# A mixer and expert kernel: each stage's end loads and splits the next stage's first weight tile

## The diff under test

Two persistent buffers, `next_high` and `next_low`, hold one split tile through all mixer stages and take the place of the first of each stage's two pairs of buffers. The stages `xt`, `ri`, `ro`, `fa`, `mg1`, `si` and `sm` load and split the first tile of the next projecting stage; that stage starts with its counters set forward. `keep_streaming` is gone from six stages (24, 32, 10, 14, 20 and 20 matmuls); it stays in `fa`. In `rc` the first gate tile is projected at the head, ahead of chunk 0's products, and every other one a chunk earlier against its recurrence, so that the last step has none. In `fp` the small projection comes after tile 0 rather than before it, and the split of the V weights comes in two halves. Some hardware loops are unrolled.

```diff
-        self.high, self.low = ([s.sb(f"{n}{b}", [P, KD, P], F32R) for b in range(2)] for n in ("w_high", "w_low"))
+        self.high, self.low = [k.next_high, s.sb("w_high", [P, KD, P], F32R)], [k.next_low, s.sb("w_low", [P, KD, P], F32R)]
...
     def start(self, eng):
-        eng.sem_inc(self.ready, 1)
+        eng.sem_inc(self.ready, 2)
+        eng.sem_inc(self.rounded, 1)
+        eng.sem_inc(self.loaded, 16)
...
 def transpose_x(nc, k):
+            @block.gpsimd
+            def _(pool):
+                pool.wait_ge(x_in[1], 16)
+                pool.dma_start(w[:, :, :], k.w_tiles[T_WA]).then_inc(w_in, 16)
+                pool.wait_ge(w_in, 16)
+                split(pool, k.next_high[:, :, :], k.next_low[:, :, :], w[:, :, :], w_rounded, 1, w_ready, w_stood)
+                pool.wait_ge(w_ready, 1)
...
 def rwkv_inputs(nc, k):
                 for i in range(RT):
                     store_v(i)
+                    if i >= RT - 2:
+                        w.load(sp, k, len(tiles), i - RT + 2, T_GATE)
...
-                keep_streaming(nc, k, ps_a[:, 0, :], 24)
...
 def rwkv_chunks(nc, k):
-                keep_streaming(nc, k, ps_m[0][:, :], 32)
...
                         if front is None:
-                            fill(back, 4 * n, 4 * n + 4)
                             continue
                         if n < 2:
                             products(front, back, n)
-                        if n == 2:
-                            fill(back, 6, 8)
-                        if n == 3:
-                            fill(back, 8, 10)
+                        if n >= 2 and back is not None:
+                            fill(front[0], 2 * n + 2, 2 * n + 4)
...
+                fill(0, 0, 16)
                 steps(pe, step)
...
 def rwkv_merge(nc, k):
+                sp.dma_start(w[:, :, :], k.w_tiles[T_FQ]).then_inc(w_in, 16)
...
+                    if i == 2:
+                        pool.wait_ge(w_in, 16)
+                        split(pool, k.next_high[:, :, :], k.next_low[:, :, :], w[:, :, :], w_rounded, 1, w_ready, w_stood)
...
 def fox_project(nc, k):
-                keep_streaming(nc, k, ps[0][:, 0, :], 10)
                 pe.sem_inc(projected, 2)
-                pe.wait_ge(small_ready, 1)
-                project_parts(nc, ps_s[0:SMALL, :, :], (high_small, low_small), x).then_inc(small_done, 1)
-                with pe.Fori(0, pairs) as i:
+                for i in range(pairs):
                     for b in range(2):
                         pe.wait_ge(parted, 2 * i + b + 1)
                         w.project(nc, k, ps[b], 2 * i + b, b).then_inc(projected, 1)
+                        if 2 * i + b == 0:
+                            pe.wait_ge(small_ready, 1)
+                            project_parts(nc, ps_s[0:SMALL, :, :], (high_small, low_small), x).then_inc(small_done, 1)
...
 def fox_attend(nc, k):
+            @block.gpsimd
+            def _(pool):
+                pool.wait_ge(loaded[1], 128)
+                pool.dma_start(w[:, :, :], k.w_tiles[T_GATE + KD]).then_inc(w_in, 16)
+                pool.wait_ge(w_in, 16)
+                split(pool, k.next_high[:, :, :], k.next_low[:, :, :], w[:, :, :], w_rounded, 1, w_ready, w_stood)
+                pool.wait_ge(w_ready, 1)
...
 def ssm_inputs(nc, k):
-                with sp.Fori(0, NCONV) as t:
+                for t in range(1, NCONV):
                     w.load(sp, k, t, t + T_XBC)
+                w.load(sp, k, NCONV, T_Z)
...
-                keep_streaming(nc, k, ps[0][:, 0, :], 14)
...
 def ssm_mix(nc, k):
-                w.load(sp, k, 0, 0, T_Z)
+                w.start(sp)
                 rows(0)
                 rows(1)
                 growth(0)
-                w.load(sp, k, 0, 1, T_Z)
                 w.load(sp, k, 1, 0, T_Z + 1)
                 w.load(sp, k, 1, 1, T_Z + 1)
...
 def merge_branch(nc, k, n, first):
-                keep_streaming(nc, k, ps_g[0][:, 0, :], 20)
...
 def merge_ssm(nc, k):
-                keep_streaming(nc, k, ps[0][:, 0, :], 20)
```

More of the change, by code:

```diff
@@ L221, with __init__ @@
     HK = KD // 2
-    def __init__(self, s, used):
+    def __init__(self, s, used, k):
         self.full = s.sb("w", [P, self.HK, P])
-        self.high, self.low = ([s.sb(f"{n}{b}", [P, KD, P], F32R) for b in range(2)] for n in ("w_high", "w_low"))
+        self.high, self.low = [k.next_high, s.sb("w_high", [P, KD, P], F32R)], [k.next_low, s.sb("w_low", [P, KD, P], F32R)]
         self.loaded, self.rounded, self.ready, self.stood = (s.sem(n) for n in (
@@ L228, in __init__, with start @@
         self.used = used
+    def start(self, eng):
+        eng.sem_inc(self.ready, 2)
+        eng.sem_inc(self.rounded, 2)
+        eng.sem_inc(self.loaded, 32)
     def load(self, eng, k, t, j, tile):
@@ L252, with __init__ @@
     HK = KD // 2
-    def __init__(self, s, used):
+    def __init__(self, s, used, k):
         self.full = s.sb("w", [P, self.HK, P])
-        self.high, self.low = ([s.sb(f"{n}{b}", [P, self.HK, P], F32R) for b in range(2)] for n in ("w_high", "w_low"))
+        self.high, self.low = ([t[:, b * self.HK:(b + 1) * self.HK, :] for b in range(2)] for t in (k.next_high, k.next_low))
         self.loaded, self.rounded, self.ready, self.stood = (s.sem(n) for n in (
@@ L259, in __init__, with start, cut @@
         self.used = used
+    def start(self, eng):
+        eng.sem_inc(self.ready, 2)
+        eng.sem_inc(self.rounded, 2)
+        eng.sem_inc(self.loaded, 32)
     def load(self, eng, k, u, tile, j):
-        if not (isinstance(u, int) and u == 0):
-            eng.wait_ge(self.ready, u)
+        eng.wait_ge(self.ready, u)
         eng.dma_start(self.full[:, :, :], k.w_tiles[bass.ds(tile, 1), :, j * self.HK:(j + 1) * self.HK, :].rearrange(
             "a p k c -> (a p) k c")).then_inc(self.loaded, 16)
-    def cut(self, pool, u, j, first=False):
-        if not first:
-            pool.wait_ge(self.used, u - 1)
+    def cut(self, pool, u, j):
+        pool.wait_ge(self.used, u - 1)
         pool.wait_ge(self.loaded, u * 16 + 16)
@@ L277, in transpose_x @@
         ps = [s.ps(f"t{b}", [P, KD, P]) for b in range(2)]
+        w = s.sb("w", [P, KD, P])
         consts_in = s.sem("consts_in")
+        w_in, w_rounded, w_stood, w_ready = (s.sem(n) for n in ("w_in", "w_rounded", "w_stood", "w_ready"))
         x_in = [s.sem(f"x_in{b}") for b in range(2)]
@@ L360, in rwkv_inputs @@
         bonus_out = s.sem("bonus_out")
-        w = HalvedWeights(s, projected)
+        w = HalvedWeights(s, projected, k)
         tiles = [T_WA, T_G] + [t + i for i in range(RT) for t in (T_K, T_R)] + [T_V + i for i in range(RT)]
@@ L402, in load @@
                     w.load(sp, k, t, j, tiles[t])
-                load(0, 0)
-                load(0, 1)
+                w.start(sp)
+                load(1, 0)
+                load(1, 1)
                 sp.dma_start(w_up[0:HD, :], k.rwkv_w_up).then_inc(up_loaded, 16)
                 sp.dma_start(w_up[HD:P, :], k.rwkv_a_up).then_inc(up_loaded, 16)
-                load(1, 0)
-                load(1, 1)
                 load(2, 0)
@@ L457, in _ @@
                 store_bonus(last)
+                sp.wait_ge(w.ready, 2 * len(tiles) + 2)
                 sp.wait_ge(inv_out, 64)
@@ L462, in _ @@
             def _(pool):
-                for t in range(len(tiles)):
+                for t in range(1, len(tiles)):
                     for j in range(2):
                         w.cut(pool, t, j)
+                for j in range(2):
+                    w.cut(pool, len(tiles), j)
                 pool.wait_ge(solved, 1)
@@ L810, in rwkv_chunks @@
         used, gate_kept, gate_out = (s.sem(n) for n in ("used", "gate_kept", "gate_out"))
-        w = UnitWeights(s, used)
+        w = UnitWeights(s, used, k)
         (z5_done, z5_copied, x5_done, x5_copied, z6_done, z6_copied, x6_done, x6_copied) = (s.sem(n) for n in (
@@ L840, in step @@
                     if front is None:
-                        w.load(sp, k, 2 * back[0], T_GATE + back[0], 0)
-                        w.load(sp, k, 2 * back[0] + 1, T_GATE + back[0], 1)
                         return
@@ L865, in step @@
                     if back is not None:
-                        w.load(sp, k, 2 * back[0], T_GATE + back[0], 0)
-                        w.load(sp, k, 2 * back[0] + 1, T_GATE + back[0], 1)
+                        for j in range(2):
+                            w.load(sp, k, 2 * c + j, T_GATE + c, j)
+                w.start(sp)
                 steps(sp, step)
@@ L872, in _, with fill @@
             def _(pe):
-                keep_streaming(nc, k, ps_m[0][:, :], 32)
                 mm = nc.tensor.matmul
                 pe.wait_ge(ready, 2)
[L877 to L880, removed]
+                def fill(c, lo, hi):
+                    first = isinstance(c, int) and c == 0
                     for n in range(lo, hi):
                         j, half, d = n // 8, n // 4 % 2, n % 4
-                        if n % 8 == 0:
```

(103 more changed lines are left out.)

6 lines of the change are left out of this document (2 added, 4 removed).

## What the kernel has to compute

```python
def hybrid_mixer(x, w_in, ...):
    proj = x @ w_in
    p_rwkv = proj[..., :OFF_FOX]
    p_fox = proj[..., OFF_FOX:OFF_SSM]
    p_ssm = proj[..., OFF_SSM:OFF_GATE]
    p_gate = proj[..., OFF_GATE:].reshape(Bsz, S, N_BRANCHES, D)
    o_r, o_f, o_m = rwkv7_mixer(p_rwkv, ...), fox_mixer(p_fox, ...), mamba2_mixer(p_ssm, ...)
    gates = jax.nn.sigmoid(p_gate + gate_bias)
    merged = (gates[:, :, 0] * (o_r @ w_br_rwkv) + gates[:, :, 1] * (o_f @ w_br_fox)
              + gates[:, :, 2] * (o_m @ w_br_ssm))
    return merged @ w_out

x = layer_norm(ALPHA * x + hybrid_mixer(...)); x = layer_norm(ALPHA * x + moe_ffn(x, ...))
```

## Where the time went without the edit

| | us |
|---|---|
| median of 3 runs (lowest, highest) | 2597.69 (2594.93, 2601.07) |
| the profiled execution, its own time | 2602.09 |
| its span in the profile | 2600.4 |
| TensorE busy in the span | 2244.8 |
| VectorE, ScalarE, GpSimd busy | 1293.9, 900.1, 560.8 |
| mean granted TensorE clock | 0.932 |

### Profiler output for the unedited kernel

The page is one execution under the profiler, slowest core; times in us unless marked ns, Lnnn a source line. Parts: engine busy times, 40 slices in busy tenths (PEclk is TensorE's granted clock), DMA queues, the critical chain, the costliest instruction groups (busy, mean ns, idle before and its releaser), DMA issues. The chain is left out here.

```text
span 2600.4 us, 31858 instructions
## 1 busy us (share of the span) xinstructions
PE 2244.8 (86%) x12096; PEld 1816.1 (70%) x12097; DVE 1293.9 (50%) x1360; ACT 900.1 (35%) x842; POOL 560.8 (22%) x405
## 2 busy tenths in 40 slices
PE   6998699988898998989969979979569999999960
PEld 5666577765587886877858758768557787787750
DVE  1567311114400564114647730335567888888846
ACT  2652111213100332111213321110237777777733
POOL 1222101112420001314535423310012222122102
PEclk9999699999999899999989989989779999999985
DMA  3244433313242332122323221122359999999946
GB/s 111 86 132 128 137 82 95 96 65 139 106 142 55 87 75 90 61 77 81 113 69 106 94 105 49 45 111 81 129 224 384 393 401 386 388 396 384 404 166 267
DMA packets 124739, 425.16 MB, mean 163 GB/s; under 512 B 33440, under 2 KB 54816, under 8 KB 111728
## 3 DMA queue, kind: packets, MB, share of 16 engines
q1 hardware_dynamic: 107072, 355.34, 38.7%
q10 hardware_dynamic: 8272, 35.65, 3.4%
q0 software_dynamic: 9312, 33.04, 3.4%
HBM read 349.86 MB, written 74.12 MB: 163 GB/s over the span
## 5 line engine op out<-in xcount | busy, mean ns | idle before, releaser
L2922 DVE TENSOR_TENSOR ex_sb_low<-landed,high 128x4096 fp32r<-128x4096 f32 x96 | 424.7, 4425 | 122.2 <-ACT high L2863 114.4
L2863 ACT CAST high<-landed 128x4096 fp32r<-128x4096 f32 x93 | 337.7, 3632 | 97.9 <-DMA landed<-exp_gate 51.4
L2779 POOL COPY ex_sb_idx<-slot_token 128x1 uint32 x32 | 70.0, 2187 | 484.6 <-PE ex_ps_x L2801 407.5
L158 PE MATMUL mg_ps_g<-x_high,mg_sb_w_high 128*128 128x512 f32 x384 | 151.8, 395 | 14.2 <-POOL mg_sb_w_low L185 9.3
L159 PE MATMUL mg_ps_g<-x_low,mg_sb_w_high 128*128 128x512 f32 x384 | 150.8, 393 | 0.0
L160 PE MATMUL mg_ps_g<-x_high,mg_sb_w_low 128*128 128x512 f32 x384 | 150.7, 392 | 0.0
L183 POOL CAST mg_sb_w_high<-mg_sb_w 128x1024 fp32r<-128x1024 f32 x24 | 24.9, 1039 | 448.2 <-DMA mg_sb_w<-w_tiles 301.1
L158 PE MATMUL ex_ps_g<-high,ex_sb_xt 128*128 128x512 f32 x256 | 106.3, 415 | 9.7 <-DVE ex_sb_xt L2917 9.5
L158 PE MATMUL ex_ps_y<-high,ex_sb_ht 128*128 128x512 f32 x256 | 104.6, 409 | 9.8 <-DVE ex_sb_ht L2934 9.8
L159 PE MATMUL ex_ps_g<-ex_sb_low,ex_sb_xt 128*128 128x512 f32 x256 | 103.0, 402 | 0.0
L160 PE MATMUL ex_ps_g<-high,ex_sb_xt 128*128 128x512 f32 x256 | 102.8, 402 | 0.0
(11 more groups left out here) (505 smaller groups left out, 5619.1 us busy)
## 6 DMA issues: line engine op xcount, KB each, us to landing
landed<-exp_gate SPq DMA_DIRECT2D x31, 2048.0 KB
landed<-exp_up SPq DMA_DIRECT2D x31, 2048.0 KB
landed<-exp_down SPq DMA_DIRECT2D x31, 2048.0 KB, 9.7
y_slots<-ex_sb_y ACTq DMA_DIRECT2D x32, 512.0 KB, 10.8
chunk_ch<-slab SPq DMA_DIRECT2D x4, 2048.0 KB
merged_d<-room SPq DMA_DIRECT2D x16, 512.0 KB, 3.0
room<-merged_d ACTq DMA_DIRECT2D x2, 4096.0 KB, 15.7
mg_sb_w<-w_tiles SPq DMA_DIRECT2D x16, 512.0 KB, 3.6
```

Of the source, the lines that this page charges most:

```text
L158: nc.tensor.matmul(out, lhs[0], rhs[0], start=start, stop=False)
L2779: nc.gpsimd.tensor_copy(idx[b][:, :], k.slot_token[:, bass.ds(e, 1)]).then_inc(idx_ready, 1)
L2863: nc.scalar.copy(high[part][:, :], k.landed[part][:, :]).then_inc(high_ready[part], 1)
L2922: nc.vector.tensor_tensor(low[part][:, :], k.landed[part][:, :], high[part][:, :], ALU.subtract).then_inc(low_ready[part], 1)
```

## A guess before measuring

Bound: after each barrier TensorE runs filler, then idles until GpSimd splits the first weight tile, 63.25 us over seven windows. Seven stage gains sum to 50 us: 2597.7 - 50 = 2548 us, range 2528 to 2568.

## On the chip

The edit saved 1.7% of the run time.

The changed kernel takes 2554.88 us, the median of 4 runs (2551.54 to 2557.47), against 2599.38 us (2594.93 to 2605.96) for the kernel before on the same chip. The ratio is 0.9832 with a 95% interval of 0.9805 to 0.9860, so 44.5 us by the medians.

The account below looks back on a forecast made before the run.

Parts of the forecast that it names:

- Fox merge: Head of the Fox merge stage: 20 filler matmuls become real ones, plus 7.3 us idle, 12.1 us won.
- SSM inputs: Head of the SSM input stage: 14 filler matmuls become real ones, plus 2.2 us idle, 5.5 us won.
- SSM mixing: Head of the SSM mixing stage: no filler, 8.49 us idle, of which 7 counted as won.
- SSM merge: Head of the SSM merge stage: 20 filler matmuls become real ones, plus 2.0 us idle, 6.8 us won.
- The price of a head: At relieved stage heads: each filler matmul becoming real wins 0.24 us (4.82 for 20), plus the window's idle rest.
- RWKV inputs: Head of the first RWKV stage: 24 filler matmuls become real ones, plus 2.55 us idle, 8.3 us won.
- The chunk stage: One gate tile (48 matmuls, 11.6 us) moves from last step to head, ending 2 us after chunk loads; 8 us net.
- Fox projections: Head of the Fox projection stage: 10 filler matmuls become real ones, 2.4 us won.
- a sum of 50: Whole kernel: 8.3 + 2.4 + 12.1 + 5.5 + 6.8 + 7 + 8 = 50 us won.
- The way to a slower kernel: Seven barriers each wait 7.66 us for unhidden load and split, chunk stage loses its 8: 2610 us, chance 0.03.

## Afterwards

### Why the prediction was right in its time and wrong in two of its terms

The forecast was 2548 us with a range of 2528 to 2568, and 2554.88 us were measured, against 2599.38 before. **The main cause is the one it named: each stage's first weight tile comes split from the stage before, so that TensorE no longer waits for it behind the barrier.** With four of these stages (Fox merge, SSM inputs, SSM mixing, SSM merge) loading their own first tile again, the kernel took 2586.78 us, 31.9 us more than with the change, and GpSimd's split ended the wait at each head again. The same four stages gained 37.4 us between the profiles of before and after, and lost 34.0 of them in that run.

- **The price of a head.** The forecast counted each filler matmul (one whose result is overwritten) that becomes a real one at the fast rate, 0.24 us, and added the time that TensorE stood idle. For these four stages that gave 31.4 us (12.1 + 5.5 + 7 + 6.8), and 37.4 were measured, somewhat more at each but the last; 34.0 of them hang on the tile, and what the unrolled loops and the dropped filler share in the other 3.4 stays open. The filler was worth little: without it alone, the kernel before took 2602.69 us, 2.8 us more.
- **RWKV inputs: 8.3 us forecast, 1.2 measured.** At the head the gain came: ScalarE took the first projected tile 13.3 us into the stage instead of 22.9. ScalarE before (the stage begins at 33.41) and after (at 34.75):

```profile
56.33 1.12 ACT L594 ACTIVATE ri_sb_kx<-ri_ps_a,ri_sb_keep 128x1024 f32<-128x1024 f32 x1 [25.05 <-PE ri_ps_a L160]
```
```profile
48.05 1.12 ACT L617 ACTIVATE ri_sb_kx<-ri_ps_a,ri_sb_keep 128x1024 f32<-128x1024 f32 x1 [15.46 <-PE ri_ps_a L160]
```

  It was lost at the other end. The forecast looked only at the head that the change relieves, not at the stage that must now load and split one more tile. Most of the loss is placed: the second half of the gate tile was loaded after the last V store, and GpSimd, whose program has the split ahead of its copy of the solved inverse, came to that copy only at 275.99 us, though VectorE was done at 265. The stage ended where it had ended before, at 284.4 us. With the gate tile loaded two stores earlier the stage took 244.09 us rather than 249.64, so 5.5 of the 7.1 us missing came back; the rest isn't placed. Beside that, the stage that turns x took 1.3 us more, with one tile more to load (34.2 to 34.8 us in the four kernels that load it there, 33.3 to 33.4 in the two that don't).
- **The chunk stage: 8 us forecast (10 won at its tail, 2 lost at its head), 6.8 measured, by other parts.** One gate tile moved from the last step to the head. At the tail, from the start of the sigmoid that opens the last step (552.19 us before, 557.53 after) to the next stage (578.73 and 572.02), 26.5 us became 14.5, so 12 were won where 10 were forecast. At the head the forecast had the tile end 2 us after the chunk's loads; in fact the first products were masked 19.9 us into the stage instead of 14.1, since TensorE first waited 5.0 us for VectorE to zero the state, which the gate tile doesn't read. With the wait put behind the tile it was 14.8 us, and the stage took 281.75 rather than 287.63. (The kernel with both this and the earlier load of the gate tile took 2546.05 us, but its interval overlaps that of the changed kernel; the stage times are of one profile each.)
- **Fox projections: 2.4 us forecast, 12.4 measured.** The forecast priced ten filler matmuls at the head, as if TensorE waited there for the first tile, and passed over the new order in the same stage. What its real work needed first were the small weights: with the old order put back and the tile still split ahead, its real work began 4.3 us into the stage, where before it was 4.4 and after 1.8. That stage took 158.68 us, so 8.05 of the 12.4 hang on the order, and 4.3 are left for the tile, the dropped filler and the unrolled loop. The whole kernel with the old order took 2556.34 us, 1.5 more than the changed one, so the order's worth is seen in this stage and not in the total. Before, TensorE stood 7.62 us at the third tile, since VectorE's low part of the first tile came behind a chain of small operations. That chain was drawn out by GpSimd's split of the V weights; with the old order but no first tile to split, GpSimd began that split 10.6 us into the stage instead of 17.9, the chain up to the low part took 24.1 us instead of 28.5, and TensorE stood 3.44 us. VectorE before, at two of these operations, and GpSimd in the same stretch:

```profile
684.63 4.51 DVE L1438 TENSOR_TENSOR room<-room 48x1024 f32<-48x1024 f32 x1
692.64 6.49 DVE L1440 SCALAR_TENSOR_TENSOR room<-room 16x1024 f32<-16x1024 f32 x1 [3.50 <-ACT room L1389]
```
```profile
683.91 4.15 POOL L183 CAST fp_sb_high_v<-mixer_oT 128x4096 fp32r<-128x4096 f32 x1 [1.27 <-DMA mixer_oT<-w_fox_v]
688.24 9.80 POOL L185 TENSOR_TENSOR fp_sb_low_v<-mixer_oT,fp_sb_high_v 128x4096 fp32r<-128x4096 f32 x1 [0.18 <-POOL fp_sb_high_v L183]
```

  The same two operations took 1.22 us each after the change, when GpSimd was idle:

```profile
689.37 1.22 DVE L1474 TENSOR_TENSOR room<-room 48x1024 f32<-48x1024 f32 x1
694.08 1.22 DVE L1476 SCALAR_TENSOR_TENSOR room<-room 16x1024 f32<-16x1024 f32 x1 [3.50 <-ACT room L1420]
```

- **The rest.** The RWKV merge came out 2.1 us longer in the profile, attention 1.8, and the output projection with the experts 1.8. None of that is put down to the change: attention alone, with the same work on TensorE, ran from 184.68 to 191.11 us in the kernels profiled.

Between the two profiles the kernel gained 50.8 us, between the medians 44.5, against a sum of 50. The sum came so near because its errors cancelled: by the profiles 10.0 us more from the Fox projections and 6.0 more from the four later stages stand against 8.4 less from the RWKV inputs with the stage ahead of them, 1.2 less from the chunks and 5.7 less in stages that the sum left out. The way to a slower kernel, seven loads and splits hidden nowhere, came true at one end only, that of the RWKV inputs.

### What to carry to other kernels

Where stages are parted by barriers, the first operand of the next one can be made ready in the stage before; its worth is read at the head, as the filler that becomes work plus the idle rest, once it is clear that the head waits for this operand and no other (the Fox head's first work needed its small weights). Then look at the giving stage as carefully as at the taking one: a late load and split ahead of an engine's last piece of work can delay the barrier by most of what was to be saved, here 5.5 us. And a wait that stood in front of filler has to be moved when real work takes the filler's place.

### What the runs showed of the hardware

VectorE's operations between two SBUF tensors stretched while GpSimd worked: one that takes 1.22 us took 4.51 and ended 1.1 us after GpSimd's cast, and one of 1.22 us took 6.49 and ended 1.1 us after GpSimd's subtraction (688.24 + 9.80 = 698.04 against 692.64 + 6.49 = 699.13). Alone each takes 1.22 us, so each looks to have begun only about when GpSimd's instruction ended: it waits, it doesn't share. The Trainium skill says so in "SBUF — State Buffer", section "SBUF: two separate sides": the port pair that the two engines share is an exclusive lock, and the loser blocks for the whole instruction. The two ends 1.1 us behind GpSimd's agree with it. An operation on one tensor did the same: the scaling that takes 0.69 us before and after took 4.82 with the old order put back, where it met GpSimd's subtraction, and ended 0.6 us after it. VectorE and GpSimd in that kernel:

```profile
677.26 4.82 DVE L1467 TENSOR_SCALAR room<-room 48x1024 f32<-48x1024 f32 x1
```
```profile
672.48 9.04 POOL L185 TENSOR_TENSOR fp_sb_low_v<-mixer_oT,fp_sb_high_v 128x4096 fp32r<-128x4096 f32 x1 [0.18 <-POOL fp_sb_high_v L183]
```

The attention stage took 184.68 us in one kernel and 191.11 in another for the same work, with TensorE's granted clock at 0.50 and 0.70 from 20 to 40 us into the stage in the slower one, and at 0.95 and 1.00 in the faster. What makes it so was not tried, but a stage whose own work didn't change moved by 6 us, which is as much as some terms of this sum.
